# Modulation slices formed whole between two weight blocks, and turned by VectorE in 32x32 blocks

### Which function is being tuned?

```python
def trunk_layer(x, c, pos, lp, ret_mix, att_mix):
    ...
    mods = jax.nn.silu(c) @ w_ada + b_ada                 # (1024 -> 6*1024), one row per sequence
    sh1, sc1, gt1, sh2, sc2, gt2 = [t[:, None, :] for t in jnp.split(mods, 6, axis=-1)]
    h = rmsnorm(x, g_mix) * (1.0 + sc1) + sh1
    u = h @ w_in                                          # retention, attention and gates
    ...
    mixed = jax.nn.sigmoid(m_r) * (y_r @ w_br_ret) + jax.nn.sigmoid(m_a) * (y_a @ w_br_att)
    x = x + gt1 * (mixed @ w_out)
    h2 = rmsnorm(x, g_ffn) * (1.0 + sc2) + sh2
    x = x + gt2 * (jnp.square(jax.nn.relu(h2 @ w_up)) @ w_down)
```

### What was edited?

A slice of the merge and down stages is formed in one piece, all 32 matmuls behind one weight block; in the merge the six slices now stand behind blocks 11, 16, 21, 26, 31 and 36 of the 40 of both turns, and in the down stage behind block 5 of each turn. Its weights come in four loads of 512 KB sent together: two into `ada_w`, two into a second home, `ada_m` over a part of the attention output that is no longer read, or `ada_d` over `hhi` during the down stage. The weight columns are taken in another order, so that of every 128 columns the g-th 32 land in column group g. VectorE then turns the rows itself, with one transpose in 32x32 blocks, and TensorE's transpose is gone in all 24 slices.

```diff
+MIX_AT = (11, 16, 21, 26, 31, 36)
+MIX_SENT = (10, 17, 22, 27, 32, 37)
+DOWN_AT, DOWN_SENT = 5, (6, 4)
...
-    def ada_load(eng, l, s, half):
-        r = ada_ring(l, s)
-        for q in (2 * half, 2 * half + 1):
-            eng.wait_ge(ada_used, r * 4 + q + 1)
-            eng.dma_start(ada_w[:, q % 2, :, :], w_ada[l, q * 2 * P:(q + 1) * 2 * P, s * ADA_C:(s + 1) * ADA_C]
-                          .rearrange("(k p) n -> p k n", p=P)).then_inc(ada_full[q % 2], 16)
+    def ada_part(r, q):
+        return ada_w[:, q, :, :] if q < 2 else (ada_d if ADA_M <= r < ADA_M + ADA0 else ada_m)[:, q - 2, :, :]
+    def ada_load(eng, r):
+        l, s = ada_place(r)
+        if r:
+            eng.wait_ge(ada_used, r)
+        for q in range(4):
+            eng.dma_start(ada_part(r, q), w_ada[l, q * 2 * P:(q + 1) * 2 * P, s * ADA_C:(s + 1) * ADA_C]
+                          .rearrange("(k p) n -> p k n", p=P)).then_inc(ada_full[q // 2], 16)
...  # sync engine, merge
                                 load(c, j, [rows(w, l, k, i * (2 * BC) + (base + g * BC))])
+                                if 20 * i + j in MIX_SENT:
+                                    n = MIX_SENT.index(20 * i + j)
+                                    if n == 0:
+                                        sp.wait_ge(y_ready, l * (3 * HEADS) + HEADS)
+                                    ada_load(sp, l * (ADA_M + ADA0) + n)
...  # sync engine, down
-                        if l < DEPTH - 1 and j in (1, 5):
-                            ada_load(sp, l + 1, i, j // 4)
+                        if l < DEPTH - 1 and j == DOWN_SENT[min(i, 1)]:
+                            if i == 0:
+                                sp.wait_ge(blk_used, c.blk + SPLIT)
+                            ada_load(sp, ADA_M + i)
...  # VectorE
-            v.tensor_copy(ada_s[:, :], x[:, 0:P]).then_inc(ada_cp, 1)
-        def ada_cols(l, s, x):
-            dve.wait_ge(ada_tr, ada_number(l, s) + 1)
+            c.op(v.tensor_copy(ada_s[:, :], x[:, 0:P]))
+            c.settle()
+            c.op(v.transpose(ada_s[:, :], ada_s[:, :]))
+            c.settle()
             at = l * 6 * KT + s * 4
-            v.tensor_tensor(modT[:, s * 4:s * 4 + 4, :], x[:, 0:P].rearrange("p (g b) -> p g b", g=4)[:, :, 0:NSEQ],
+            v.tensor_tensor(modT[:, s * 4:s * 4 + 4, :], ada_s[:, :].rearrange("p (a b) -> p a b", a=4)[:, :, 0:NSEQ],
...  # TensorE
-                ins = t.matmul(x[32 * g:32 * g + 32, 0:P], cT[:, k, :], w[:, g * P:(g + 1) * P],
+                ins = t.matmul(x[32 * g:32 * g + 32, 0:P], cT[:, k, :], w.rearrange("p (a g i) -> p g a i", a=4, g=4)[:, g],
...
-        def ada_turned(l, s, x):
-            pe.wait_ge(ada_cp, ada_number(l, s) + 1)
-            turned(x[:, 0:P], ada_s[:, :]).then_inc(ada_tr, 1)
+        def ada_products(r):
+            if r is None:
+                return
+            pe.wait_ge(mod_ready, ada_number(*ada_place(r)))
+            for k in range(KT):
+                if k % 4 == 0:
+                    pe.wait_ge(ada_full[k // 4], r * 32 + 32)
+                ins = ada_product(X[3], k, ada_part(r, k // 2)[:, k % 2, :], k == 0, k == KT - 1)
+            ins.then_inc(ada_used, 1)
...  # TensorE, at the start
                     ins = ada_product(X[3 - 3 * n], k, ada0_w[:, s, k, :], k == 0, k == KT - 1)
-                    if n and k == 3:
-                        ada_turned(0, slices[0], X[3])
                 ins.then_inc(ada_mm, 1)
...
-            ada_turned(0, slices[1], X[0])
```

More of the change, by code:

```diff
@@ L177, in trunk @@
     xT = sb("xT", [P, KT, TOK])
+    dstack = ExitStack()
+    ada_d = sb("ada_d", [P, 2, 2, ADA_C], stack=dstack)
+    dstack.close()
     hhi = sb("hhi", [P, KT, TOK], F32R)
@@ L216, in trunk @@
     xstack.close()
+    astack = ExitStack()
+    pad_a = sb("pad_a", [P, 2 * HEADS * TOK], stack=astack)
+    ada_m = sb("ada_m", [P, 2, 2, ADA_C], stack=astack)
+    astack.close()
     ystack = ExitStack()
@@ L296, in trunk @@
     adaf_full = [sem(f"adaf_full{s}") for s in range(ADA_F)]
-    ada_used, ada_mm, ada_cp, ada_tr, mod_ready = (
-        sem(n) for n in ("ada_used", "ada_mm", "ada_cp", "ada_tr", "mod_ready"))
+    ada_used, ada_mm, mod_ready = (sem(n) for n in ("ada_used", "ada_mm", "mod_ready"))
     sq_ready, sq_used, moda_ready, std_ready, rstd_ready, hp_ready, hs_ready, hhi_ready, h_ready = (
@@ L360, in ada_ring, with ada_place, mixed, lowered @@
         return l * (ADA0 + ADA_M) + s - ADA0
-    def ada_load(eng, l, s, half):
-        r = ada_ring(l, s)
-        for q in (2 * half, 2 * half + 1):
-            eng.wait_ge(ada_used, r * 4 + q + 1)
-            eng.dma_start(ada_w[:, q % 2, :, :], w_ada[l, q * 2 * P:(q + 1) * 2 * P, s * ADA_C:(s + 1) * ADA_C]
-                          .rearrange("(k p) n -> p k n", p=P)).then_inc(ada_full[q % 2], 16)
+    def ada_place(r):
+        l = 0 if r < ADA_M else 1
+        return l, r - l * ADA_M + (0 if l else ADA0)
+    def ada_part(r, q):
[7 more added lines that the diff above has]
+                          .rearrange("(k p) n -> p k n", p=P)).then_inc(ada_full[q // 2], 16)
+    def mixed(l, at):
+        return l * (ADA_M + ADA0) + MIX_AT.index(at) if at in MIX_AT else None
+    def lowered(l, i, j):
+        return ADA_M + i if l == 0 and j == DOWN_AT else None
     def wide(ap):
@@ L455, in _ @@
                             for k in range(ks):
[L456 to L459, removed]
                                 load(c, j, [rows(w, l, k, i * (2 * BC) + (base + g * BC))])
+                                if 20 * i + j in MIX_SENT:
[3 more added lines that the diff above has]
+                                    ada_load(sp, l * (ADA_M + ADA0) + n)
                                 j += 1
-                    ada_load(sp, l, ADA0 + i * 3 + 2, 1)
             for i in range(S_OUT.turns):
@@ L1011, in _, with ada_turned @@
         v.tensor_copy(rstd[:, :], G[2][:, 0:TOK]).then_inc(rstd_ready, 2)
-        def ada_rows(l, s, x):
+        def ada_turned(c, l, s, x):
             n = ada_number(l, s)
@@ L1018, in ada_rows @@
             elif s < ADA0 + ADA_M:
-                dve.wait_ge(ada_used, ada_ring(l, s) * 4 + 6)
+                dve.wait_ge(ada_used, ada_ring(l, s) + 1)
             else:
@@ L1022, in ada_rows @@
             if n:
-                dve.wait_ge(ada_tr, n)
-            v.tensor_copy(ada_s[:, :], x[:, 0:P]).then_inc(ada_cp, 1)
-        def ada_cols(l, s, x):
-            dve.wait_ge(ada_tr, ada_number(l, s) + 1)
+                dve.wait_ge(mod_ready, n)
+            c.op(v.tensor_copy(ada_s[:, :], x[:, 0:P]))
+            c.settle()
+            c.op(v.transpose(ada_s[:, :], ada_s[:, :]))
+            c.settle()
             at = l * 6 * KT + s * 4
-            v.tensor_tensor(modT[:, s * 4:s * 4 + 4, :], x[:, 0:P].rearrange("p (g b) -> p g b", g=4)[:, :, 0:NSEQ],
+            v.tensor_tensor(modT[:, s * 4:s * 4 + 4, :], ada_s[:, :].rearrange("p (a b) -> p a b", a=4)[:, :, 0:NSEQ],
                             bT[:, at:at + 4].unsqueeze(2).to_broadcast([P, 4, NSEQ]), ALU.add).then_inc(mod_ready, 1)
@@ L1065, in norm @@
                     for n, s in enumerate(ADA_ORDER[2 * half:2 * half + 2]):
-                        ada_rows(0, s, X[3 - 3 * n])
-                        ada_cols(0, s, X[3 - 3 * n])
+                        ada_turned(c, 0, s, X[3 - 3 * n])
                     dve.wait_ge(mod_ready, 2 * half + 2)
@@ L1246, in merge @@
                     dve.wait_ge(y_ready, (l + 1) * (3 * HEADS))
[L1247 to L1250, removed]
+                if mixed(l, 20 * i + j - 1) is not None:
+                    ada_turned(c, *ada_place(mixed(l, 20 * i + j - 1)), X[3])
                 g, r = j // 10, j % 10
@@ L1276, in up @@
                     low(c, j + 1)
-                if first and j > 1:
-                    ada_cols(l, ADA0 + ADA_M + j - 2, X[j - 1])
                 if first and j in (1, 2):
-                    ada_rows(l, ADA0 + ADA_M + j - 1, X[j])
+                    ada_turned(c, l, ADA0 + ADA_M + j - 1, X[j])
                 if j % 2:
@@ L1330, in _ @@
                         low(c, j + 1)
[L1331 to L1334, removed]
+                        if lowered(l, i, j - 1) is not None:
+                            ada_turned(c, *ada_place(lowered(l, i, j - 1)), X[3])
                     for n, e in enumerate(S_DOWN.groups[0]):
@@ L1349, in _ @@
         pe.sem_inc(blk_used, SPLIT)
-        pe.sem_inc(ada_used, 2)
         pe.sem_inc(sq_used, KT)
@@ L1612, in merge @@
                                 (probabilities, None, attended, retained, last_states)[j](c)
-                        if j == 6 and i == 0:
+                        if i == 0 and j == MIX_AT[0]:
                             pe.wait_ge(pair_ev, c.head * 4 + P0)
[L1615 to L1622, removed]
+                        ada_products(mixed(l, 20 * i + j))
                         j += 1
@@ L1638, in up @@
                          normed=first and j < 2)
```

(3 more changed lines are left out.)

### What does the profiler show before the change?

One profiled execution on the slowest core, in us unless ns is written; L12 is line 12 of the kernel. 1 busy time (PEld: TensorE's weight loads), 2 busy tenths in 40 slices (PEclk: granted clock), 3 DMA queues, 4 the chain that ended last, 5 costly groups with the idle time before them and its releaser, 6 DMA issues.

```text
span 1849.2 us, 34850 instructions
## 1 busy us (share of the span) xinstructions
PE 1821.6 (99%) x11926; PEld 1641.2 (89%) x11926; DVE 904.2 (49%) x1370; ACT 776.9 (42%) x1459; POOL 356.1 (19%) x459
## 2 busy tenths in 40 slices
PE   6999999999999999999999999999999999999998
PEld 5878888889999989999988788888899999999998
DVE  3455555556433575543354555555563336655333
ACT  3444444446332344432234444444452323545222
POOL 2243333331000120000023333333300002100000
PEclk9999999999999999999999999999999999999999
DMA  9788888885746634454538788888756566334333
GB/s 349 193 205 202 202 202 202 202 202 186 232 148 217 216 92 125 136 182 149 201 96 220 196 204 205 203 203 203 203 196 195 175 199 206 103 120 129 126 126 102
DMA packets 443392, 335.32 MB, mean 181 GB/s; under 512 B 150363, under 2 KB 402205, under 8 KB 443302
## 3 DMA queue, kind: packets, MB, share of 16 engines
q1 hardware_dynamic: 429584, 285.83, 55.2%
q0 software_dynamic: 12592, 44.99, 7.9%
q10 hardware_dynamic: 1126, 3.28, 0.5%
HBM read 307.27 MB, written 28.08 MB: 181 GB/s over the span
## 4 chain that ended last, share of the span: by engine, by line
PE 89%; issue 6%; DVE 2%; POOL 2%; ACT 1%; DMA 0%; ACTq 0%; DVEq 0%; POOLq 0%
PE G L1395 50%; PE G L1419 26%; PE X L1529 8%; PE X L1355 3%; PE X L1442 2%; DVE hlo L1058 0%; POOL prob L592 0%; DMA crow<-in_c_sample_dram 0%; DVE hlo L1057 0%; POOL qkR L591 0%; DVE wlo L976 0%; DVE hp L1052 0%; POOL hs L559 0%; DVE rstd L1036 0%; PE X L1437 0%
## 5 line engine op out<-in xcount | busy, mean ns | idle before, releaser
L976 DVE TENSOR_TENSOR wlo<-raw,whi 128x1024 fp32r<-128x1024 f32 x369 | 471.8, 1278 | 704.9 <-ACT whi L687 703.6
L687 ACT ACTIVATE whi<-raw 128x1024 fp32r<-128x1024 f32 x369 | 391.3, 1060 | 751.7 <-PE G L1395 451.0
L1419 PE MATMUL G<-whi,hhi 128*128 128x512 f32 x832 | 337.0, 405 | 6.0 <-DVE hlo L1058 4.4
L1419 PE MATMUL G<-wlo,hhi 128*128 128x512 f32 x832 | 325.2, 391 | 0.0
L1419 PE MATMUL G<-whi,hlo 128*128 128x512 f32 x832 | 324.8, 390 | 0.0
L1395 PE MATMUL G<-hhi,whi 128*128 128x384 f32 x768 | 260.5, 339 | 2.5 <-DVE hlo L1058 2.5
L1395 PE MATMUL G<-hhi,wlo 128*128 128x384 f32 x768 | 257.1, 335 | 0.0
L1395 PE MATMUL G<-hlo,whi 128*128 128x384 f32 x768 | 256.8, 334 | 0.0
L1419 PEld LDWEIGHTS G<-whi,hhi 128*128 128x128 f32 x832 | 156.2, 188 | 54.4 <-issue 17.0
L1395 PE MATMUL G<-ysp,whi 128*128 128x384 f32 x768 | 198.8, 340 | 0.0
L1419 PEld LDWEIGHTS G<-wlo,hhi 128*128 128x128 f32 x832 | 156.2, 188 | 34.3
(11 more groups left out here) (200 smaller groups left out, 2365.0 us busy)
## 6 DMA issues: line engine op xcount, KB each, us to landing
raw<-in_w_in_dram SPq DMA_DIRECT2D x256, 128.0 KB
raw<-in_w_in_dram SPq DMA_DIRECT2D x128, 256.0 KB
ada_w<-in_w_ada_dram SPq DMA_DIRECT2D x64, 512.0 KB, 4.8
raw<-in_w_up_dram SPq DMA_DIRECT2D x64, 512.0 KB
raw<-in_w_down_dram SPq DMA_DIRECT2D x64, 512.0 KB
raw<-in_w_in_dram SPq DMA_DIRECT2D x49, 512.0 KB
kc<-in_cache_attn_k_dram SPq DMA_DIRECT2D x64, 256.0 KB, 8.1
vc<-in_cache_attn_v_dram SPq DMA_DIRECT2D x32, 512.0 KB, 8.6
```

Source lines behind the costliest of these rows:

```text
L687: return a.activation(out, in_, ACT.Copy)
L976: v.tensor_tensor(wlo[:, j % SPLIT, :, :], raw[:, j % RAW, :, :], whi[:, j % SPLIT, :, :].bitcast(F32), ALU.subtract).then_inc(blk_split, 1)
L1419: ins = t.matmul(B[b][:, :], x[:, kp * WK + k, n * P:(n + 1) * P], w[:, k, :], start=first and k == 0 and x is hhi and w is w_hi, stop=las ...
```

### How fast was the old version?

| what | value |
|---|---|
| median of 3 runs (lowest to highest) | 1851.44 us (1851.43 to 1851.55) |
| the profiled execution's own time | 1850.79 us |
| its span in the trace | 1849.2 us |
| TensorE matmul busy | 1821.6 us, 99% of the span |
| VectorE, ScalarE, GpSimd busy | 904.2, 776.9, 356.1 us |
| chain that ended last | TensorE 89%, issue 6%, VectorE 2% |
| granted TensorE clock | full in all 40 slices of the span |
| DMA | 335.32 MB, mean 181 GB/s |
| slice weights in the merge and down stages | 64 loads of 512 KB into `ada_w` |

### Did it help?

Run time stayed within half a per cent, down by 0.23%.

| what | before | after |
|---|---|---|
| median (lowest to highest), 10 runs each | 1851.43 us (1850.63 to 1852.10) | 1846.72 us (1845.31 to 1849.60) |
| the profiled execution's own time, its span | 1850.79, 1849.2 us | 1846.62, 1845.1 us |
| TensorE matmul busy | 1821.6 us | 1814.2 us |
| VectorE busy | 904.2 us | 911.8 us |

The medians lie 4.7 us apart, where 8.9 us were forecast. The ratio is 0.9977, with an interval of 0.9968 to 0.9985: faster by some 2.8 to 5.9 us. The runs also lie further apart than before, 4.3 us instead of 1.5.

A forecast was written before the change was run, and what follows sets the result against it. TensorE, busy 99% of the span, was taken as the bound. Terms of 7.2 us (merge and down slices), 0.5 us (second norms) and 1.2 us (start) sum to 8.9 us: 1842.5 us, within 1840.0 to 1847.0 us.

The forecast's parts named there:

- The step that failed: Merge and down stages: TensorE's matmuls start back to back, so work taken out comes off the end if weights keep arriving.
- the strongest way to a slower kernel: 2 MB of loads ahead of weight blocks: TensorE waits about 1 us at each of 16 slices, 1858 us; slower 0.05.
- the term for the start: Start: TensorE no longer stops inside slice pairs nor waits 0.41 us for VectorE's copy; about 1.2 us, part perhaps hidden.
- Whole slices and dropped transposes: Merge and down: whole slice 2.08 instead of 2.40 us, transpose 0.12 us less; 0.45 us for each of 16, 7.2 us.
- After the second norms: After the second norm of each layer: two transposes go, 4 x 0.12 us, 0.5 us in all.

### Why was the prediction wrong?

The change was forecast to take 8.9 us off, to 1842.5 us within 1840.0 to 1847.0. The kernel took 1846.72 us, inside the range, but gained 4.7 us, little more than half of the forecast.

**Main cause: the first slice's weights in each layer held up a store.** With only the send time of that slice's four loads moved from weight block 10 to 12, the kernel took 1844.02 instead of 1846.72 us, so 2.7 us of the gain went there. With ten more filler matmuls (dummy products that keep TensorE busy) at the start of both kernels, the same move took the time from 1848.15 to 1842.14 us. In the first layer the four loads, 2 MB, went out 0.7 us ahead of the 1 MB store of the sample state. That store landed 9.9 us after its issue, against 5.4 us before the change and with the loads later. ScalarE waits for it before it writes split retention rows into the same memory, and the chain ScalarE, VectorE, low part of a weight block, TensorE ended in a wait of 1.31 us in one layer and 1.07 us in the other. The Trainium skill, "DMA: Bandwidth & Descriptors", section "Queues, rings and completion order", states that each DMA engine takes turns between the queues that have work for it; by that a store on one queue is slowed by loads on another, and this store, on GpSimd's queue beside loads on the sync engine's, agrees with 9.9 for 5.4 us.

**The step that failed** is that whatever leaves TensorE's queue in the merge comes off the end as long as weights keep arriving. Weights did keep arriving, and still each of the two merge stages gained only 1.25 and 1.42 us, where 2.85 us each came off once the loads went later. A burst of loads was priced, as the strongest way to a slower kernel, but as a delay of weight blocks, 1 us at each of 16 slices. It hit a store that another engine waits for, and only at the first slice of each layer. The second step that failed is the term for the start, below.

**Whole slices and dropped transposes: right in mechanism, and in size but for the down stage.** A slice formed whole cost 2.09 us where 2.08 was forecast. With the store freed, the merge stages gained 5.7 us for twelve slices, where 0.45 us each, 5.4 in all, was forecast. The four slices of the down stage gained 1.24 us where 1.8 was forecast. The missing part is no wait: in all four profiles with whole slices, the 192 products between the second and the third of these slices step by 176.6 ns on average where they stepped by 173.3, at a full clock; that makes 0.6 us, and why is not shown. After the second norms 0.6 us was gained where 0.5 was forecast.

**The start: mis-sized, and in the profile the other way.** 1.2 us was forecast from the two pairs of slices that run through at the start, with a part perhaps hidden behind VectorE's chain. Of the first pair nothing was left: the first product starts 10.86 us behind the start of the first slice, 10.85 before, because GpSimd's chain decides when it can. Of the second, 0.95 us was gained and 0.53 lost again, as TensorE arrived before VectorE's `hlo`. That makes some 0.4 us. Moreover TensorE stood idle 3.73 instead of 2.78 us before its first product and then ran at half clock, which cost 1.6 us in the profiled execution. The Trainium skill, "TensorE: Matmul & The Clock Gate", Part 1, states that an idle TensorE drops to 1.2 GHz and that activity releases it; the trace agrees, with a granted clock of 0.50 between 30 and 32 us. With ten more filler matmuls the clock stayed full in this stretch, and with the first slice's loads sent later in both kernels these filler matmuls took the time from 1844.02 to 1842.14 us. But the kernel before with its idle stretch made as long, 3.67 us, showed the half clock in its profile and still took 1851.62 us against 1851.46. The kernel before is not at full clock in all its runs either, so the clock's share of the measured shortfall stays open between 0.2 and 1.9 us.

With both losses mended the kernel took 1842.14 us, beside a forecast of 1842.5. That the two agree so closely is in part luck: the start and the down stage gave less than their terms, and from the first slice to TensorE's last matmul the profiled execution is 8.2 us shorter than that of before, where the medians differ by 9.3. The change as made did not reach the forecast.

### What carries over to other kernels?

When loads are gathered into a larger burst, list every transfer in flight beside them, stores on other queues too, and who waits for each; memory that is reused makes a store's landing a wait of the next writer. Work taken off an engine ahead of a point that another engine decides becomes idle time there, and a longer idle stretch of TensorE can cost clock afterwards; here ten more filler matmuls covered it. A wider range of times after a change can hint at transfers that compete: here it was 4.3 us (10 runs) with the store delayed and 0.9 us (5 runs) without. Before an event's start is compared between two traces, both are counted from a common event: the first slice of two executions started up to 1.0 us apart.

### What did the runs show of the hardware?

- With 2 MB of loads issued just ahead of it (in one case half of them just behind it), a 1 MB store took 9.7 to 11.0 us to land instead of 5.4, and ScalarE's wait for it grew from 0.4 to between 4.7 and 6.0 us.
- Half clock followed the idle stretches of 3.67 and 3.73 us at the start in all three profiles that have them, and in one execution a stretch of only 1.99 us in the merge, between blocks of dense matmuls. Behind 2.37 us in that same execution, behind 2.78 us at the start in the profile of before, and behind 1.31 us in the merge of the profile after, the clock stayed full. So among these stretches the length alone does not decide.
- Products of 384 columns do not always keep one step, even at a full clock and without a wait: in the kernel after, those between the first and second slice of the down stage step by 173.3 ns on average, the 192 between the second and third by 176.6 ns.
- Weights read in 32-column pieces, 512 bytes apart, cost the matmul nothing: 3.70 us for 128 records either way. VectorE's transpose of 128 x 128 float32 in 32x32 blocks took 312 ns, its copy out of PSUM 283 ns.
